# Turning normed tiles in the output stages: TensorE transposes replaced by a DMA regrouping and VectorE transposes for tiles 0 to 5

## The diff under test

Tiles 0 to 5 of each output stage are no longer turned from `XN`. SyncE waits until the normed tile's store to DRAM has landed, then reads it back by 8 DMAs of 64 KB (512-byte pieces) so that each 32-token group lies on all four partition groups, into the columns of `HT` that belong to tiles 6 and 7. VectorE turns it from there by two 128-partition transposes. Stage 1 stores its normed tiles for this, which it did not do before. Tiles 6 and 7 are turned by TensorE. The order of rows within `HT` becomes another one, and the weights of the next stages are laid out in it on the host.

```diff
-                self.by_pe = (1, 3, 5, 6, 7) if sq else tuple(range(NT))
+                self.by_pe = (6, 7)
+                self.grouped = rows_grouped.block(128 * 6)

 # pe_out_pairs: no pe_pair_turn inside the loop over pairs
-                    if p and i == 1 and 2 * p - 2 in st.by_pe:
-                        pe_pair_turn(st, 2 * p - 2)
                     if p and i == 3:
                         pe_more(2 * p - 2)
-                        pe_pair_turn(st, 2 * p - 1)

+        def sp_regroup(st, t, stored, src, per=16):
+            if t >= NT - 2:
+                return
+            Y.wait_ge(d_sn[t % 2], stored[t % 2] + per * (t // 2 + 1))
+            if t >= 2:
+                Y.wait_ge(ht_v, st.v + t - 1)
+            at = 128 * (NT - 2 + t % 2)
+            rows = src[128 * t:128 * t + 128, :].rearrange("(a t) (j q e) -> q j t a e", a=4, q=4, j=2)
+            for q in range(4):
+                to = HT[32 * q:32 * q + 32, :, at:at + 128].rearrange("p (a j) e -> p j a e", j=2)
+                for j in range(2):
+                    sync.dma_start(to[:, j], rows[q, j]).then_inc(rows_grouped.sem, 16)

-        def dve_tile_turn(st, t, quarters):
+        def dve_tile_turn(st, t):
             if t < 0:
                 return
-            V.wait_ge(xn_done, st.xn + t + 1)
...
+            V.wait_ge(rows_grouped, st.grouped + 128 * (t + 1))
+            at = 128 * (NT - 2 + t % 2)
+            for j in range(2):
+                m = vec.transpose(HT[:, 4 * j:4 * j + 4, 128 * t:128 * t + 128].rearrange("p k (a t) -> p a k t", t=32),
+                                  HT[:, :, at:at + 128].rearrange("p (a j) (f k) -> p j a k f", j=2, k=4)[:, j])
+            m.then_inc(ht_v.sem, 1)

 # dve_pairs_rms (dve_pairs_ln has the same order now)
-                dve_tile_turn(st, 2 * p - 2, (0,))
                 dve_pair(st, p, 1)
-                dve_tile_turn(st, 2 * p - 2, (1,))
+                dve_tile_turn(st, 2 * p - 2)
                 dve_pair(st, p, 2)
-                dve_tile_turn(st, 2 * p - 2, (2, 3))
                 dve_pair(st, p, 3)
-                if p:
-                    dve_turned(st, 2 * p - 1)
+                dve_tile_turn(st, 2 * p - 1)
                 dve_pair(st, p, 4)
                 dve_out_norm(st, 2 * p, gains)

 # sp_out2, per tile t
                 sync.dma_start(x2[128 * t:128 * t + 128, :], XN[t % 2]).then_inc(d_sn[t % 2].sem, 16)
                 if t + 3 < NT:
                     load_tile(x1, t + 3, out2)
+                sp_regroup(out2, t, s_out2, x2)
                 if t in (2, 4):
                     load_mix(t // 2 - 1)
```

More of the change, by code:

```diff
@@ L378, in act_tables, with natural @@
             act.activation(cosT[:, :, 16:32], tiled(kk, 8), ACT.Sin).then_inc(sin_done.sem, 1)
+        def natural(a):
+            return a.rearrange("p (j k f) -> p j k f", j=2, f=128)
         def turn_tile(src, n, b4=4, b5=5, ready=None):
@@ L386, in turn_tile @@
                 for j in range(4):
-                    k = 4 * half + j
-                    m = tr(view[:, 128 * j:128 * j + 128], src[:, 128 * k:128 * k + 128])
+                    m = tr(view[:, 128 * j:128 * j + 128], src[:, half, j])
                 m.then_inc(n.sem, 1)
@@ L1219, in act_out_squares @@
             C.wait_ge(res_done, st.res + i + 1)
[L1220 to L1224, removed]
+            if i >= 2:
                 C.wait_ge(d_sn[i % 2], stored[i % 2] + 16 * (i // 2))
@@ L1244, in program @@
         left_by_pool, right_by_pool, right_by_dve = lat_root, lat_normed, lat_out
+        rows_grouped = event("normed_rows_regrouped")
         class PairStep:
@@ L1307, in pe_pair, with grouped @@
             m.then_inc(st.made.sem, 1)
+        def grouped(a):
+            return a.rearrange("p (j f k) -> p j k f", j=2, k=4)
         def pe_pair_turn(st, t):
             P.wait_ge(ht_a, st.a_n(t))
-            P.wait_ge(ht_v, st.v + max([i + 1 for i in st.by_pe if i < t], default=0))
+            P.wait_ge(ht_v, st.v + t)
             whole = (xn_done, st.xn + t + 1)
             halves = st.half is not None and t == NT - 1
-            turn_tile(XN[t % 2], x_turned, ready=((xn_half, st.half + 1) if halves else whole, whole))
+            turn_tile(grouped(XN[t % 2]), x_turned, ready=((xn_half, st.half + 1) if halves else whole, whole))
         def pe_out_pairs(st, names, before, more=None, ahead=None, late={}, begun=0, behind=None, turned=None):
@@ L1366, in act_pairs_rms @@
                 act_pair_first(st, p)
-                if p:
-                    act_turned(st, 2 * p - 1)
                 act_out_squares(st, 2 * p, stored)
@@ L1387, in act_pairs_ln @@
                 act_pair_scale(st, 2 * p + 1, xb)
-                if p:
-                    act_turned(st, 2 * p - 2)
-                    act_turned(st, 2 * p - 1)
             if behind is not None:
@@ L1563, in program @@
         s_out1 = [d.block(16 * n) for d, n in zip(d_sx, (3, 3, 2))]
+        s_rows1 = [d.block(16 * 3) for d in d_sn]
         out1_over = over(res_done, xn_done, ht_a, ht_v, x_turned) + out1.over
@@ L1573, in sp_out1 @@
                 sync.dma_start(x1[128 * t:128 * t + 128, :], XB[t % 3]).then_inc(d_sx[t % 3].sem, 16)
+                if t < NT - 2:
+                    Y.wait_ge(xn_done, out1.xn + t + 1)
+                    sync.dma_start(x2[128 * t:128 * t + 128, :], XN[t % 2]).then_inc(d_sn[t % 2].sem, 16)
                 if t + 3 < NT:
-                    Y.wait_ge(xn_done, out1.xn + t + 1)
                     Y.wait_ge(d_sx[t % 3], s_out1[t % 3] + 16 * (t // 3 + 1))
                     load_tile(x[0], t + 3, out1)
+                sp_regroup(out1, t, s_rows1, x2)
         def stored_all(eng):
@@ L1756, in pe_fox_ahead @@
         def pe_fox_ahead():
-            P.wait_ge(ht_a, out1.a_n(4))
             P.wait_ge(ht_v, out1.v + 4)
@@ L2511, in pe_mixer_ahead @@
         def pe_mixer_ahead():
-            P.wait_ge(ht_a, out2.a_n(4))
             P.wait_ge(ht_v, out2.v + 4)
@@ L2871, in dve_layer_stats, with sp_out_ln @@
             vec.tensor_scalar(s[:, 14:15], s[:, 13:14], eps, None, ADD).then_inc(eps_done.sem, 1)
-        def sp_out_ln(st, src, *dst, late=None):
+        def sp_out_ln(st, stored, src, *dst, late=None):
             for t in range(NT):
@@ L2881, in sp_out_ln @@
                     load_tile(src, t + 3, st)
+                sp_regroup(st, t, stored, dst[0], 16 * len(dst))
         def dve_layer_norm(st, t, gains, stored, per):
@@ L2885, in dve_layer_norm @@
             V.wait_ge(d_g, gains)
-            V.wait_ge(x_turned, st.turn + 2 * t - 2)
             if t >= 2:
@@ L2906, in dve_pairs_ln @@
                 dve_pair(st, p, 1)
+                dve_tile_turn(st, 2 * p - 2)
                 dve_pair(st, p, 2)
-                if p:
-                    dve_turned(st, 2 * p - 2)
                 dve_pair(st, p, 3)
-                if p:
-                    dve_turned(st, 2 * p - 1)
+                dve_tile_turn(st, 2 * p - 1)
                 dve_pair(st, p, 4)
@@ L2948, in memory_1 @@
                 load_k(wx[1], w_xkv_2[0][:, 512:1024], d_w[2])
-            sp_out_ln(out3, x2, x3, late=memory_1)
+            sp_out_ln(out3, s_out3, x2, x3, late=memory_1)
         MT = tiled(scr(0, 2048), 8)
@@ L3118, in pe_cross @@
                     P.wait_ge(xo_done, t + 1)
-                    turn_tile(PX[t % 2], px_turned)
+                    turn_tile(natural(PX[t % 2]), px_turned)
                 for c in CROSS_VALUES.get(s, ())[2:]:
@@ L3271, in first_down @@
                 load_down(1)
-            sp_out_ln(out4, x3, x4, x5, late=first_down)
+            sp_out_ln(out4, s_out4, x3, x4, x5, late=first_down)
             load_expert(2)
@@ L3290, in pe_route_last @@
                 if k == 0:
-                    P.wait_ge(ht_a, out4.a + NT)
+                    P.wait_ge(ht_a, out4.a_n(NT))
                 if k == 4:
@@ L3778, in pe_moe_turn @@
                 P.wait_ge(xt_v, j)
-            turn_tile(XG[j % 4], xg_turned, turned_bank(j), turned_bank(j) + 1)
+            turn_tile(natural(XG[j % 4]), xg_turned, turned_bank(j), turned_bank(j) + 1)
         def turned_bank(j):
@@ L3990, in pe_all @@
                 P.wait_ge(fb_tv, t)
-                turn_tile(OTf[t], fb_turned)
+                turn_tile(natural(OTf[t]), fb_turned)
             P.wait_ge(fb_ta, NT)
@@ L4122, in act_program @@
             act_swa()
-            act_pairs_rms(out1, swa_over, None, 0, act_fox_ahead)
+            act_pairs_rms(out1, swa_over, s_rows1, 0, act_fox_ahead)
             act_fox()
@@ L4239 @@
             a = inputs[name][0].T
+        elif name in ("o_w_in", "w_in_2", "w_xq_2", "router_w_2"):
+            w = inputs[name]
+            a = w.reshape(-1, 128, 4, w.shape[-1]).swapaxes(1, 2).reshape(w.shape)
         elif name == "w_gate_up_2":
```

## The program it belongs to

```python
# block 1: RMS norms, block 2: layer norms (the first two of three shown)
x1 = x + heads1 @ e_w_out[0]            # output stage 1
z  = rms_norm(x1, o_g_in) @ o_w_in      # read by the next part, contracted over the width
x2 = rms_norm(x1 + heads2 @ o_w_out[0], g_final)            # output stage 2
z  = x2 @ w_in_2[0]
x3 = layer_norm(ALPHA * x2 + mixed @ w_mix_out_2[0], g, b)  # output stage 3
q  = x3 @ w_xq_2[0]
x4 = layer_norm(ALPHA * x3 + cross @ w_xo_2[0], g, b)       # output stage 4
router = x4 @ router_w_2
```

## The kernel as it stood

| | |
|---|---|
| median of 3 runs | 2350.29 us (2346.78 to 2351.58) |
| the profiled execution | 2345.9 us, span 2344.6 us |
| TensorE (PE) busy | 2250.1 us, 96% |
| VectorE (DVE) busy | 1438.3 us, 61% |
| TensorE transposes (L175, all stages) | 1000, 146.3 us busy |
| stage 1, window 545 to 620 us | PE busy 74.70 of 75.00, DVE 50.94 |
| stage 2, window 1255 to 1306 us | PE busy 50.04 of 51.00, DVE 35.10, DMA share 0.54 |
| stage 3, window 1666 to 1745 us | PE busy 78.51 of 79.00, DVE 50.10, DMA share 0.27 |
| stage 4, window 1990 to 2065 us | PE busy 74.17 of 75.00, DVE 48.41, DMA share 0.33 |
| granted TensorE clock in these windows | 1.00 |

### Profiler output for the unedited kernel

The page is one execution under the profiler, slowest core; times in us unless marked ns, Lnnn a source line. Parts: engine busy times, 40 slices in busy tenths (PEclk is TensorE's granted clock), DMA queues, the critical chain, the costliest instruction groups (busy, mean ns, idle before and its releaser), DMA issues.

```text
span 2344.6 us, 25543 instructions
## 1 busy us (share of the span) xinstructions
PE 2250.1 (96%) x9297; PEld 1287.0 (55%) x9297; DVE 1438.3 (61%) x2951; ACT 583.6 (25%) x1339; POOL 730.2 (31%) x565
## 2 busy tenths in 40 slices
PE   8899999999999999999999999999999999969995
PEld 4677656764444444444444566774465464448784
DVE  4544424556667888877868546667541144678877
ACT  2344433331223223323231211112110031100105
POOL 1000000016555565565456000001752105522225
PEclk9999999999999999999999999999999999979998
DMA  7000210032011011011025410110343022378986
GB/s 243 1 1 1 90 37 1 1 110 81 36 36 36 19 36 36 19 36 36 18 91 171 113 36 14 45 36 33 138 156 140 0 72 75 126 266 265 309 256 267
DMA packets 134972, 204.34 MB, mean 87 GB/s; under 512 B 17480, under 2 KB 75720, under 8 KB 134840
## 3 DMA queue, kind: packets, MB, share of 16 engines
q1 hardware_dynamic: 127208, 183.61, 23.2%
q0 software_dynamic: 6768, 18.80, 3.1%
q10 hardware_dynamic: 864, 0.22, 0.0%
HBM read 172.26 MB, written 36.19 MB: 89 GB/s over the span
## 4 chain that ended last, share of the span: by engine, by line
PE 68%; DVE 13%; POOL 8%; issue 7%; ACT 2%; DMA 2%; SPq 0%; POOLq 0%; DVEq 0%; ACTq 0%
PE banks L172 64%; PE banks L175 4%; POOL arena L2209 3%; DVE arena L3904 2%; DVE arena L2106 2%; DVE arena L2058 1%; DMA arena<-x_scratch 1%; DVE arena L2074 1%; POOL arena L1488 1%; DVE arena L2114 1%; POOL arena L1489 0%; POOL arena L1483 0%; POOL arena L1506 0%; POOL arena L1491 0%; DVE arena L931 0%
## 5 line engine op out<-in xcount | busy, mean ns | idle before, releaser
L172 PE MATMUL banks<-arena 128*128 128x512 f32 (+13 forms) x8203 | 2148.1, 451 | 55.4 <-DVE arena L483 10.7
L172 PEld LDWEIGHTS banks<-arena 128*128 128x128 f32 (+4 forms) x8203 | 1175.3, 182 | 966.9 <-issue 861.6
L260 POOL TENSOR_TENSOR arena<-arena 128x1 f32<-128x1 f32 (+1 forms) x93 | 78.8, 847 | 447.3 <-DVE arena L2745 311.8
L2209 POOL TENSOR_TENSOR arena<-arena 128x512 f32<-128x512 f32 (+3 forms) x160 | 167.2, 1047 | 130.9 <-issue 76.1
L1483 POOL TENSOR_TENSOR arena<-arena 128x512 f32<-128x512 f32 x4 | 9.3, 2323 | 572.5 <-PE banks L175 453.4
L175 PE MATMUL banks<-arena 128*128 128x128 f32 (+1 forms) x1000 | 146.3, 278 | 19.3 <-DMA arena<-x_scratch,slots 6.5
L175 PEld LDWEIGHTS banks<-arena 128*128 128x128 f32 (+1 forms) x1000 | 114.8, 141 | 58.5 <-issue 45.8
L2074 DVE TENSOR_TENSOR arena<-arena 128x512 f32<-128x512 f32 (+3 forms) x160 | 128.3, 863 | 23.6 <-ACT arena L1995 23.6
L3904 DVE STREAM_TRANSPOSE arena<-arena 32x256 f32<-32x256 f32 x304 | 132.4, 436 | 4.0
L2106 DVE TENSOR_TENSOR arena<-arena,banks 128x512 f32<-128x512 f32 (+4 forms) x160 | 89.6, 624 | 24.0 <-ACT banks L2013 24.0
L2195 POOL PARTITION_ALL_REDUCE arena<-arena x32 | 59.6, 1903 | 98.6 <-issue 89.0
(11 more groups left out here) (351 smaller groups left out, 1836.3 us busy)
## 6 DMA issues: line engine op xcount, KB each, us to landing
arena<-in_w_gate_up_dram SPq DMA_DIRECT2D x17, 2048.0 KB, 11.3
x_scratch<-arena SPq DMA_DIRECT2D x40, 512.0 KB, 2.9
arena<-in_w_down_dram SPq DMA_DIRECT2D x17, 1024.0 KB, 12.7
arena<-in_o_w_in_dram SPq DMA_DIRECT2D x32, 512.0 KB, 5.4
arena<-x_scratch SPq DMA_DIRECT2D x32, 512.0 KB, 6.0
arena<-in_x_dram SPq DMA_DIRECT2D x16, 512.0 KB, 7.2
arena<-in_w_in_dram SPq DMA_DIRECT2D x16, 512.0 KB, 7.2
arena<-in_w_xkv_dram SPq DMA_DIRECT2D x4, 2048.0 KB, 10.4
```

The costliest lines, as they stand in the source:

```text
L172: return pe.matmul(o, a, b, start=start, stop=stop)
L260: return pool.tensor_tensor(y, v, mhalf[:, 0:v.shape[1]], ALU.pow)
L2209: m = pool.tensor_tensor(su, sx(g, h, 0, 0)[:, 0, :] if g and c == 1 else su, s, ADD)
```

## Timing with the edit

The edit cost 0.8% of the run time.

The changed kernel takes 2369.23 us (median) against 2350.76 us before: the ratio is 1.008, with a 95% interval of 1.006 to 1.010, so it is slower by about 0.8%. One of its four executions took 7721.1 us and is left out of the ratio; what happened in it was not looked into. The profiled execution took 2368.07 us (before: 2345.9 us).

The account below looks back on a forecast made before the run. TensorE was taken to bound all four output stages. Stage 2 about 12 us longer, against 13 us saved in the others and 1 us of small waits, was given as 2348 us, between 2336 and 2360.

Parts of the forecast that it names:

- 12 us more in stage 2: Stage 2: stalls behind late regrouped rows of tiles 3 and 5 make it end about 12 us later, saved turns included.
- 13 saved elsewhere: Stages 1, 3 and 4: TensorE turns taken away save 13 us, at 0.87 us a turn.
- 1 of small waits: Stages 1, 3 and 4: waits of 0 to 2 us, mostly hidden by TensorE's ring of banks, leave 1 us.
- TensorE bounds the stages, and a turn costs it 0.87 us: All four output stages: TensorE is busy nearly throughout; 18 turns fewer at 0.87 us save at most 15.7 us.
- In stage 2 the loads put tile 3's and tile 5's stores off: Stage 2: weight loads delay the stores; VectorE's addition comes 9 us late, TensorE waits some 5 us, then some 9 more.
- Stages 1, 3 and 4 save 13 us and pay 1 us of small waits: Stages 1, 3 and 4: saved TensorE turns give 13 us, and waits for regrouped rows cost 1 us.
- 8 to 10 us before its turn comes: Stages 1, 3 and 4: a normed tile has about 8 to 10 us for its round trip, so waits are 0 to 2 us.
- The size of the parts: Each regrouped tile's added latency: store landed 3.2 us, 8 issues about 3 us, landing about 2 us.
- The strongest way to the other side, 2358 us,: Stage 2 stalls as long or longer, stages 3 and 4 losing 4 us each to late regroups in their last pair: 2358 us.

## Afterwards

### Why the prediction was wrong

I forecast 2348 us with a range of 2336 to 2360; the kernel took 2369.23 us. (The forecast's own terms, 12 us more in stage 2 against 13 saved elsewhere and 1 of small waits, add up to no change, 2350 us.) Two steps failed: the 12 us that stages 1, 3 and 4 were to save did not come, because each tile's round trip was priced by itself; and the longer stage 2 was sized by TensorE's waits alone, with nothing for the half clock behind them.

The main cause of the outcome is a chain of waits in stage 2, which took 97.5 us instead of 80.2. It has two halves. The first is the order of SyncE's queue: the read-back makes SyncE wait for the even tile's store, then issue 8 DMAs, then the mixer's weight loads (4 x 512 KB), and only then the odd tile's store, which lands behind those loads after 6.53 us (tile 3) and 7.81 us (tile 5). The second is VectorE's order: it stands 8.87 and 9.01 us for those rows, with the additions that GpSimd and TensorE need behind that wait. Undoing either half is enough. With the loads issued one tile later, and nothing else changed, stage 2 took 82.5 us and the kernel 2351.9 us instead of 2369.23. With the odd tile's turn placed behind the even tile's norm on VectorE, and the loads where they were, stage 2 took 79.7 us.

Point by point:

- *TensorE bounds the stages, and a turn costs it 0.87 us.* Right. 18 turns, 144 transposes, went away. With the odd tile's turn moved on VectorE, stage 1 shortened by 2.5 us for 3 turns fewer. Not in the sum: the turns that TensorE kept took 0.95 us each in the new row order instead of 0.87.
- *In stage 2 the loads put tile 3's and tile 5's stores off.* The mechanism was right, and right within 2 to 3 us: tile 3's store was forecast near 1264 and its rows near 1276, and they came at 1266.26 and 1278.30. The term, "about 12 us later", was too small against 17.3, and it was made up otherwise. The forecast had TensorE wait some 5 us for GpSimd's operands behind tile 3 and some 9 us at the end; the trace has 3.2 and 5.5. It put at nothing what made up for that and more. A pause of 4.40 us (before: 1.25) came from tile 1's rows, ahead of the weight loads. And the clock: behind pauses of 4.40, 3.23 and 5.52 us TensorE was granted 0.57, 0.51 and 0.50 of its 2.4 GHz for some microseconds, that is 1.2 GHz for most of that time. The 96 products behind the first two took 47.13 us instead of the 41.44 of a run without such pauses, tile 6's turn 1.95 instead of 0.87, and the 24 matmuls behind it 6.46 instead of 5.48: 7.7 us in all. The waits come to 11.9 us more than before; with the 7.7 us, and 2.6 us of saved turns taken off, that is 17.0 of the 17.3 us. The Trainium skill, "TensorE: Matmul & The Clock Gate", Part 1, says that idle time sends the clock to half rate and activity releases it; the rows agree.
- *Stages 1, 3 and 4 save 13 us and pay 1 us of small waits.* This is the step that failed most, by 14 us: stages 1 and 3 saved 1.3 us each, and stage 4 came out 4.6 us longer, 2.0 us more in all where 12 us less was forecast. I priced each tile's round trip by itself ("8 to 10 us before its turn comes"). They are not apart: the odd tile's store waits in SyncE's queue until the even tile's store has landed and its 8 issues are out. In stage 1 the norm of tile 4 ended at 590.78 us and tile 5's rows were there at 606.8: 2.90 (store) + 3.65 (8 issues) + 0.5 (issue of another store) + 3.65 (the odd tile's store) + 3.2 (7 issues) + 2.05 (the last one's landing), 16 us with the gaps. In VectorE's order the odd turn stands ahead of the addition that the next even norm needs, so the sum is a loop that carries its lateness from pair to pair, beside 24 us of products. In stage 4, where two stores are awaited for each tile (3.6 to 4.3 us), TensorE's pairs are bound by it: the odd turns start at 2020.16, 2049.13 and 2074.76 us, 29.0 and 25.6 us apart, and TensorE's waits in the stage came to 8.6 us more than before. The test was to move the odd turn behind the even norm: stage 1 then saved 2.5 us, stage 3 3.4 us, and the kernel stood 7.8 us ahead of the one before at the start of stage 4.
- *The size of the parts.* A store with no weight loads ahead of it took 2.9 to 3.65 us (forecast 3.2), and a landing of 2.0 us was as forecast; 8 issues took 3.65 us and not 3, and up to 5.0.
- *What I overlooked:* in stage 4 TensorE itself waits for each turned tile before the products behind it, because the router's part needs some of them. Alone this cost nothing more (2368.74 us without five of the seven waits), but it is what holds back the better order: with the odd turn moved and the waits kept, stage 4 took 129.2 us and the kernel 2359.07.
- *The strongest way to the other side, 2358 us,* had stalls in stage 2 and late regroups in stages 3 and 4, 4 us each. Stage 2 and stage 4 (4.6 us) came as it says, stage 3 gained 1.3 us all the same, and the sum stayed below what came.

That it was not the cost of the work itself is shown: the same DMAs and transposes took 2351.9 us with the loads moved, and 2344.6 us with the odd turn moved and five of the seven direct waits of stage 4 gone as well, against 2347.53 for the kernel before. Only then is a gain left, of 0.1% (ratio 0.998 to 1.000), where 15.7 us of transposes went away.

What stays open is stage 4: with all three edits (loads later, odd turn behind the norm, fewer direct waits) it is still 3.9 us longer than before. 5.2 us of TensorE's wait for tile 3 are seen there, and 2.2 us of slower matmuls behind it, but no run took that wait away. Behind stage 4's last turn the changed kernel needs 279.5 us to the end, against 276.9. 2.0 of these 2.6 us are the clock again: the last turn took 1.98 us instead of 1.32 and the 16 matmuls behind it 3.59 instead of 2.21, at a granted clock of 0.50. Why the clock stood lower just there was not tried; the other runs had 275.6 to 279.5 us.

### What to carry to other kernels

Work taken from the bounding engine is worth its time only if what replaces it is a chain that fits between the same two points: draw the round trip of all tiles that share one queue in series (here 16 us for two tiles), not of one. A DMA issue that has to wait for an earlier one's landing holds everything behind it in that engine's queue, so look at what stands there (here 2 MB of weights, 15 us of stage 2) and put it behind the last store that someone waits for. In an in-order engine, place an operation that waits for a transfer behind those that others need. And price a pause of TensorE above its length: here pauses of 3 to 5.5 us cost another 2 to 3 us each at the lower clock.

### What the runs showed of the hardware

- A 64 KB DMA of 512-byte pieces takes SyncE 0.43 us to issue and lands after 2.0 us; eight of them 3.65 us, while one 512 KB store takes 0.34 us to issue. When weight loads stood in front of it, a store's issue took 1.73 us. The Trainium skill, "DMA: Bandwidth & Descriptors", Anatomy of one DMA — SWDGE (gpsimd) path, says that DMA engines don't wait on semaphores and that the wait happens on the issuing sequencer; the trace agrees, since SyncE issued nothing of the read-back or behind it until the store had landed, after 2.9 us.
- A 128x512 block transpose on VectorE took 1.08 us on all partitions, two per tile 2.1 us; before, the sixteen 32x256 ones took 7 us per tile (0.44 us each). This part of the change did what it says, and VectorE's busy time in stage 1's window fell from 50.94 to 41.04 us, without being worth anything to the end.
- TensorE's clock after a pause, as granted: 0.57, 0.51 and 0.50 in the 6, 6 and 3 us behind pauses of 4.40, 3.23 and 5.52 us in stage 2, and 1.00 in the run where the longest pause of that stretch was 0.97 us. The same 96 products took 47.13 and 41.44 us.
